# First loads reordered, decay constants made later, and modulation products moved out of the attention of a two-block transformer kernel

### Which function is being tuned?

```
sh1, sc1, gt1, sh2, sc2, gt2 = split(silu(c) @ w_mod[i] + b_mod[i])
csh1, ..., cgt2              = split(silu(c_ctx) @ w_mod[i] + b_mod[i])
h   = rmsnorm(x) * (1 + sc1) + sh1          # the context with csc1, csh1
x   = x + gt1 * mixer(h)                    # attention + fourier + convolution, merged by gates
x   = x + gt2 * experts(rmsnorm(x) * (1 + sc2) + sh2)
```

### Which lines change?

Six things are changed.

1. SP issues `cols` first, then the first tile, then `crow`, `const` and `hrow`; the copies of x and ctx go out ahead of the wait for the place of tile number 4.
2. The decay constants are made behind the first block instead of at the start, on ACT and on DVE.
3. At the start DVE scales the rows of x ahead of taking over PE's part and of making the scales; ACT waits for a new semaphore (`shift_ready`) before it writes its first columns.
4. `mod_b` is gone: the attention makes no products. Its 8 tiles join the merge, which has 36 tiles now, in 7 lots of 5, 5, 5, 6, 5, 5, 5.
5. 16 of these tiles (tiles 8 to 23 of layer 1) are multiplied with silu(c) alone: 2 products instead of 4. The lots have 16, 16, 16, 18, 16, 16 and 14 products.
6. Within a lot the tiles with 4 and with 2 products stand in turn, in places 4 and 5 in turn, each lot beginning with place 4.

```diff
+            whole = [(0, i) for i in range(12, 24)] + [(1, i) for i in range(8)]
+            alone = [(1, i) for i in range(8, 24)]
+            for j in range(DC - 1):
+                a, b = whole[(20 * j + 6) // 7:(20 * j + 26) // 7], alone[16 * j // 7:16 * (j + 1) // 7]
+                rest.append([it for pair in itertools.zip_longest(a, b) for it in pair if it])
...
-        s.mod_early = mod_items(rest[0:4], (5,))
-        rest = rest[4:]
+        s.mod_early = mod_items([(0, i) for i in range(8, 12)] if l == 0 else [], (5,))
...
-        s.mod_b = mod_items(rest[0:2], (4, 5))
...
         s.merge = [merge_item(0), merge_item(1)]
-        s.mod_b += mod_items(rest[2:8], (4, 5))
...
-            s.mods.append(mod_items(rest[8 + 4 * j:12 + 4 * j], (4, 5)))
+            s.mods.append(mod_items(rest[j] if j < len(rest) else [], (4, 5)))
...
         def _(sp_e):
-            sp_e.dma_start(const[:], w["const"]).then_inc(params_in, 16)
-            sp_e.dma_start(cols[:], w["cols"]).then_inc(params_in, 16)
-            sp_e.dma_start(hrow[:], w["hrow"].partition_broadcast(P)).then_inc(params_in, 16)
-            crow = grow[:, :, :].rearrange("p s d -> p (s d)")
-            sp_e.dma_start(crow, w["crow"].partition_broadcast(P)).then_inc(crow_in, 16)
+            sp_e.dma_start(cols[:], w["cols"]).then_inc(cols_in, 16)
...
             for it in pl.items:
+                if it is pl.items[4]:
+                    for t in range(4):
+                        src = w["x"] if t < 2 else w["ctx"]
+                        sp_e.dma_start(x[:, t, :], src[(t % 2) * P:(t % 2 + 1) * P, :]).then_inc(x_in, 16)
...
                 for old in it.before.values():
                     release(old)
-                if it is pl.items[4]:
-                    for t in range(4):
...
                 sp_e.dma_start(W(it), w[it.kind][it.l, it.i]).then_inc(weights_in[it.cut, it.at], 16)
+                if it is pl.items[0]:
+                    crow = grow[:, :, :].rearrange("p s d -> p (s d)")
+                    sp_e.dma_start(crow, w["crow"].partition_broadcast(P)).then_inc(crow_in, 16)
+                    sp_e.dma_start(const[:], w["const"]).then_inc(params_in, 16)
+                    sp_e.dma_start(hrow[:], w["hrow"].partition_broadcast(P)).then_inc(params_in, 16)
...
-            pe.wait_ge(params_in, 48)
             pe.wait_ge(cond_ready, 2)
...
+                if l == 0:
+                    pe.wait_ge(params_in, 32)
                 norm_transposes(s.norm1, XN["norm1", l], 4)
...
-            act.wait_ge(params_in, 48)
+            act.wait_ge(cols_in, 16)
...
+                if (l, which) == (0, 0):
+                    act.wait_ge(shift_ready, 1)
                 for j in range(1, DC, 2):
...
+            def merge_products(lot, b):
+
+                units = [(it, m, st) for it in lot for m in range(2)
+                         for st in range(1 if it.l == 1 and it.i >= DC else 2)]
+                for it, m, st in units[len(units) * b // BRANCH:len(units) * (b + 1) // BRANCH]:
...
                     mod_products(s.mod_a, 0, 4 * len(s.mod_a))
+                    norm_rows(0, 3, l, 0)
+                    norm_rows(3, 4, l, 0)
                     for share in s.mod_pe:
                         modulation(*share)
                     need(junk_written[1])
                 if l == 0:
                     need(scales(l, 0))
-                    norm_rows(0, 3, l, 0)
-                norm_rows(3, 4, l, 0)
+                    dve.nop().then_inc(shift_ready, 1)
+                else:
+                    norm_rows(3, 4, l, 0)
...
-                        mod_products(s.mod_b, j, j + 1)
...
-                        mod_products(s.mods[j], (0, 5, 10)[b], (5, 10, 16)[b])
+                        merge_products(s.mods[j], b)
```

More of the change, by code:

```diff
@@ L491, in build @@
         params_in = sem("params_in")
+        cols_in = sem("cols_in")
+        shift_ready = sem("shift_ready")
         x_in = sem("x_in")
@@ L1175, in _ @@
             A(grow[:, :, :], grow[:, :, :], ACT.Silu).then_inc(crow_ready, 1)
[L1177 to L1181, removed]
             def squares(a, b, before, buf):
@@ L1381, in x_columns @@
                     A(hT_b[:, jj * 512:(jj + 1) * 512], bank(g)[:, :], ACT.Copy).then_inc(ring_free[g % RING], 1)
+            v = did(A(sp[:, 0:8], C("lru_a_param", 0, 8), ACT.Abs))
+            need(v)
+            A(sp[:, 8:16], sp[:, 0:8], ACT.Exp, scale=-1.0).then_inc(sp_ready, 1)
+            act.wait_ge(sp_ready, 2)
+            A(sp[:, 24:32], sp[:, 16:24], ACT.Ln).then_inc(sp_ready, 1)
             r = pl.lru
@@ L1633, in mod_products @@
                         junk_written[st] = did(V.tensor_tensor(mods, mods, bc(bias, 2, [P, 2, 2]), ALU.add))
+            def merge_products(lot, b):
+                units = [(it, m, st) for it in lot for m in range(2)
+                         for st in range(1 if it.l == 1 and it.i >= DC else 2)]
+                for it, m, st in units[len(units) * b // BRANCH:len(units) * (b + 1) // BRANCH]:
+                    one = it.l == 1 and it.i >= DC
+                    k = m if one else st
+                    if m == 0 and st == 0:
+                        here(dve, it)
+                    need(junk_written[k])
+                    ins = V.tensor_tensor_reduce(junk[k], W(it)[:, m * D:(m + 1) * D], grow[:, st, :], 1.0, 0.0,
+                                                 ALU.mult, ALU.add, mod[:, it.l, 2 * it.i + m, st:st + 1])
+                    if m == 0 or (st == 0 and not one):
+                        junk_written[k] = did(ins)
+                        continue
+                    ins.then_inc(mod_read, 1)
+                    dve.wait_ge(mod_read, it.count)
+                    need(junk_written[0])
+                    sets = 1 if one else 2
+                    bias = C("b_mod", it.l * 6 * DC + 2 * it.i, 2)
+                    mods = mod[:, it.l, 2 * it.i:2 * it.i + 2, 0:sets]
+                    junk_written[k] = did(V.tensor_tensor(mods, mods, bc(bias, 2, [P, 2, sets]), ALU.add))
             def scales(l, which):
@@ L1639, in scales @@
                 sc = 3 * which + 1
+                n = 1 if (l, which) == (1, 1) else 2
                 return did(V.scalar_tensor_tensor(
-                    amod[:, l, which, :, :], mod[:, l, sc * DC:(sc + 1) * DC, :], 1.0,
-                    bc(C(gname, l * DC, DC), 2, [P, DC, 2]), ALU.add, ALU.mult))
+                    amod[:, l, which, :, 0:n], mod[:, l, sc * DC:(sc + 1) * DC, 0:n], 1.0,
+                    bc(C(gname, l * DC, DC), 2, [P, DC, n]), ALU.add, ALU.mult))
             def norm_rows(a, b, l, which):
@@ L2065, in _ @@
                 add_to_x(s.exp + n - 1, n - 1, ytmp)
+            dve.wait_ge(sp_ready, 1)
+            V.tensor_scalar(sp[:, 16:24], sp[:, 8:16], 1.0, None, ALU.add).then_inc(sp_ready, 1)
+            dve.wait_ge(sp_ready, 3)
+            v = did(V.tensor_scalar(sp[:, 32:40], sp[:, 16:24], 1.0, None, ALU.subtract))
+            need(v)
+            v = did(V.tensor_tensor(sp[:, 32:40], sp[:, 8:16], sp[:, 32:40], ALU.subtract))
+            need(v)
+            v = did(V.reciprocal(sp[:, 40:48], sp[:, 16:24]))
+            need(v)
+            v = did(V.tensor_tensor(sp[:, 32:40], sp[:, 32:40], sp[:, 40:48], ALU.mult))
+            need(v)
+            v = did(V.tensor_tensor(sp[:, 24:32], sp[:, 24:32], sp[:, 32:40], ALU.add))
+            need(v)
+            v = did(V.tensor_scalar(sp[:, 0:8], C("lru_a_param", 0, 8), -1.0, 0.0, ALU.mult, ALU.max))
+            need(v)
+            v = did(V.tensor_tensor(sp[:, 24:32], sp[:, 24:32], sp[:, 0:8], ALU.add))
+            need(v)
+            V.tensor_scalar(sp[:, 32:40], sp[:, 24:32], -LRU_C, None, ALU.mult)
+            V.tensor_scalar(sp[:, 40:48], sp[:, 24:32], -2.0 * LRU_C, None, ALU.mult).then_inc(sp_ready, 1)
             r = pl.lru
```

27 lines of the change are left out of this document (4 added, 23 removed).

### What did one profiled run look like?

How to read it: one execution, slowest core, us unless ns; L and a number is a source line. 1 busy time by engine, 2 the same in 40 slices (tenths; PEclk the granted TensorE clock), 3 DMA queues, 4 the chain that set the end, 5 groups by cost and what they waited for, 6 DMA issues and landing times. The chain is left out here.

```text
span 3683.8 us, 34544 instructions
## 1 busy us (share of the span) xinstructions
PE 3062.6 (83%) x9132; PEld 1634.9 (44%) x9132; DVE 2106.1 (57%) x4951; ACT 995.1 (27%) x2925; POOL 1063.4 (29%) x820
## 2 busy tenths in 40 slices
PE   7789998777777777777778997777777899988998
PEld 5454444223322332233235864223222667774776
DVE  5888824676667767677647216676675342214223
ACT  2240012333333333333323112333332310014100
POOL 0000001555555555555520003555554100000000
PEclk9899999999999999999998999999999999998999
DMA  6125624999999999999951238999999534431343
GB/s 255 69 92 210 223 85 176 421 422 422 421 421 422 422 421 422 422 419 421 422 244 60 94 142 346 421 422 422 421 422 422 200 144 154 153 138 63 137 154 114
DMA packets 133022, 1037.41 MB, mean 282 GB/s; under 512 B 14768, under 2 KB 14896, under 8 KB 16304
## 3 DMA queue, kind: packets, MB, share of 16 engines
q0 software_dynamic: 110592, 805.36, 52.6%
q1 hardware_dynamic: 22320, 230.70, 16.7%
HBM read 1034.95 MB, written 1.05 MB: 281 GB/s over the span
## 5 line engine op out<-in xcount | busy, mean ns | idle before, releaser
L985 PE MATMUL wide<-arena 128*128 128x512 f32 x2304 | 1074.2, 610 | 345.0 <-ACT arena L1367 345.0
L1544 POOL DMA_INDIRECT arena<-in_uv_tab,arena x576 | 781.9, 1358 | 640.4 <-PE wide L985 546.7
L2031 DVE CUSTOM_DVE_ANT_0 arena<-arena,xn 128x1024 f32<-128x1024 f32 x576 | 704.3, 1225 | 383.3 <-DMA arena<-in_uv_tab,arena 370.6
L985 PEld LDWEIGHTS wide<-arena 128*128 128x128 f32 x2304 | 418.5, 191 | 972.2 <-ACT arena L1367 550.3
L985 PE MATMUL wide<-hT_b,arena 128*128 128x512 f32 x768 | 360.7, 613 | 124.1 <-ACT arena L1367 124.1
L1358 ACT ACTIVATE arena<-arena 128x2 f32<-128x2 f32 x384 | 78.7, 205 | 1219.4 <-DVE arena L2031 1219.4
L1080 PE MATMUL ring<-hT_b,wbuf 128*128 128x256 f32 x1536 | 343.8, 383 | 2.4 <-ACT hT_b L1381 2.4
L1544 POOL DMA_INDIRECT hT_b<-in_uv_tab,arena x192 | 258.5, 1346 | 233.7 <-PE wide L985 186.7
L1080 PEld LDWEIGHTS ring<-hT_b,wbuf 128*128 128x128 f32 x1536 | 295.3, 192 | 62.0 <-issue 23.2
L2031 DVE CUSTOM_DVE_ANT_0 hT_b<-hT_b,xn 128x1024 f32<-128x1024 f32 x192 | 235.1, 1224 | 149.4 <-DMA hT_b<-in_uv_tab,arena 149.4
L985 PEld LDWEIGHTS wide<-hT_b,arena 128*128 128x128 f32 x768 | 140.1, 192 | 344.4 <-ACT arena L1367 202.8
(11 more groups left out here) (267 smaller groups left out, 3017.6 us busy)
## 6 DMA issues: line engine op xcount, KB each, us to landing
wbuf<-in_w_ffn SPq DMA_DIRECT2D x48, 1536.0 KB, 6.3
wbuf<-in_w_mod_rows SPq DMA_DIRECT2D x44, 1024.0 KB, 5.0
wbuf<-in_w_m SPq DMA_DIRECT2D x16, 2048.0 KB, 8.4
arena<-in_uv_tab,arena POOLq DMA_INDIRECT x576, 12.5
wbuf<-in_w_out SPq DMA_DIRECT2D x4, 2048.0 KB, 7.4
wbuf<-in_w_query SPq DMA_DIRECT2D x4, 2048.0 KB, 7.5
wbuf<-in_lru_in SPq DMA_DIRECT2D x4, 2048.0 KB, 11.6
wbuf<-in_w_a SPq DMA_DIRECT2D x4, 1344.0 KB, 12.1
```

The lines of the kernel that those rows point to most:

```text
L985: last = mm(wbank(g)[:, h * 512:(h + 1) * 512], dg[:, k % SLOTS, :], uv[k % SLOTS][:, D + h * 512:D + (h + 1) * 512], start=False, stop=False,
L1544: nc.gpsimd.indirect_dma_start(uv[k % SLOTS], None, w["uv_tab"], bass.IndirectOffsetOnAxis(ap=ixf[:, par, k:k + 1], axis=0))\
L2031: V.tensor_tensor_reduce(u, u, xn[:, t, :], 1.0, 0.0, ALU.mult, ALU.add, dots[:, par, k:k + 1]).then_inc(dot_done, 1)
```

### What were the times without the change?

| | |
|---|---|
| median of 3 runs | 3690.22 us |
| the profiled execution | 3685.56 us |
| its span | 3683.8 us |
| PE busy | 3062.6 us (83%) |
| DVE busy | 2106.1 us (57%) |
| ACT busy | 995.1 us (27%) |
| POOL busy | 1063.4 us (29%) |
| DMA, mean over the span | 282 GB/s |

### Did it help?

New time over old: 0.9940, so faster.

| | before | after |
|---|---|---|
| median of the comparison (4 runs each) | 3689.84 us | 3666.65 us |
| lowest and highest | 3687.57, 3690.50 | 3665.87, 3668.14 |
| the profiled execution | 3685.56 | 3668.14 |
| its span | 3683.8 | 3666.3 |

The ratio is 0.9940, 95% interval 0.9928 to 0.9952: 18 to 27 us faster. The kernel after was run again twice on other chips beside the kernel before: 0.9946 (0.9932 to 0.9959; 3668.12 against 3687.88 us, 5 and 21 runs) and 0.9951 (0.9937 to 0.9965; 3669.54 against 3688.93, 5 and 9 runs), so that 19 to 20 us is the better figure.

A forecast was written before the change was run, and what follows sets the result against it. DVE was taken to bound the convolution and layer 0's attention, PE the merge, and a chain of waits the start. Start -2.7, attention -15 and merge +1 gave -16.7: 3690.2 - 16.7 = 3673.5 us, range 3666 to 3682.

The forecast's parts named there:

- Attention: Layer 0's attention: a head falls from 11.06 to 9.2 us without products; eight heads gain 15 us, ends 11 and 19.
- Start: Kernel start: earlier loads and DVE's new order bring early products and the convolution 2.7 us earlier; ends 0.7 and 5.
- the order on DVE: Kernel start: scales and PE's share behind the rows of x save about 0.7 us between last product and 45.44.
- the first early tile's wait: Kernel start: the first early tile, 0.82 us late before, should be there in time, gaining 0.8 us.
- Clock: PE's transposes at the start: PE idles longer before them, yet no loss from a lower clock was charged.
- the -13.6: The forecast's sum if the 3.13 us before the columns doubled at 1.2 GHz, the start losing 0.4 instead of winning 2.7.
- Merge: Layer 0's merge: DVE falls some 7 us behind, the second output tile's slack shrinks; 1 us lost, ends 0 and 8.
- Decay constants: Second block: making them there fits into ACT's 8.30 us of idle time; 0 charged, ends 0 and 0.5.
- The reference of the sum: Whole kernel: sums made on the 3685.56 us execution, subtracted from the median 3690.22, with the same 4.66 difference assumed after.
- the place chain: Rival, merge: one load in three takes 7.2 us instead of 5.0, holding up output tiles; 3682 us, chance 0.18.
- the loads: Rival, merge: all three loads of a lot take 7.2 us, some 34 us of PE waiting; 3706 us, chance 0.05.
- the head: Rival, attention: its chain of steps keeps a head at 10.5 us, gaining 4.5 only; 3684 us, chance 0.07.

The follow-up runs named there:

- the crowded merge: Kernel after, but in each lot the second tile too lies in place 4 (places 4, 4, 4, 5, 4): 3733.58 us, 1.0117 of the kernel before.

### Why was the prediction right or wrong?

Forecast 3673.5 us, measured 3666.65, near the low end of the range. Taken step by step:

- **Attention** (-15, with heads of 9.2 us): -14.35 against the profiled execution (89.24 to 74.89), heads of 9.21. The way PE becomes the bound was right. The 9.2 is made up a little differently: PE is busy 8.9 us for each head (71.42 / 8), not 8.7, and waits about 0.3 for others, not 0.5. That DVE's time was the whole of the cost was not: half the products still cost 4.4 us by delaying the scaling.
- **Start** (-2.7): -1.95. The early products came 2.5 earlier, close to the 2.7, but partly by luck: the third tile gave 0.4 where 1.2 was charged for the loads, the order on DVE 0.8 (0.7) and the first early tile's wait 0.8 (0.8), and about 0.5 came from columns that took less time, which no term had. Why the loads gave so little stays open. The step that failed is "the convolution is its work, and what makes it begin earlier moves everything behind it": the convolution was last by only 0.57, PE's projections set the end behind that, and they gained 1.6.
- **Clock** (nothing charged): nothing was lost, as the columns began 49.46 - 46.27 = 3.19 us after the third row of x was done, 3.13 before. But the reason given for it was wrong, and that it came out was luck. The two equal rows were taken for one at each level of TensorE's clock, by the 1.00 of the earlier trace rows and the 0.50 of the earlier trace rows. PE's own rows in the kernel before, the first norm's first 16 transposes and then the second norm's 32:

```profile
47.58 3.68 PE L695 MATMUL ring<-const,xn 128*128 128x128 f32 x16 [3.75 <-DVE xn L1650]
...
552.21 3.50 PE L695 MATMUL ring<-const,xn 128*128 128x128 f32 x16 [4.78 <-DVE xn L1650]
...
556.34 2.00 PE L695 MATMUL ring<-const,xn 128*128 128x128 f32 x16 [0.63 <-DVE hT_b L1658]
```

The first 16 of the first norm take 3.68 us, as long as those that ran at 0.50 in the second norm (3.50), while the same work takes 2.00 once the clock is up. So PE stood at the lower level (1.2 GHz) in both norms. The trace's record of the clock begins at 53.64 us, and the view counts what lies ahead of that as 1.00. In the kernel after, whose record begins at 51.57 us, it is the same:

```profile
46.42 3.65 PE L700 MATMUL ring<-const,xn 128*128 128x128 f32 x16 [6.89 <-DVE xn L1665]
...
50.51 2.46 PE L700 MATMUL ring<-const,xn 128*128 128x128 f32 x16 [0.45 <-DVE hT_b L1673]
```

It idled for 6.89 us before the transposes, 3.75 in the kernel before, and that isn't what put it there: in the two runs in which PE came to them after 0.63 and 1.28 us (the rows of x ahead of the fourth tile) they took the same 3.65. So longer idling had nothing to lower. The rule of the Trainium skill's page "TensorE: Matmul & The Clock Gate", section "What's actually happening", by which an idle array falls to 1.2 GHz, was therefore not put to the test here, and the two rows don't speak against it; the -13.6 worked out by it couldn't come, as the 3.13 already was a time at the lower level. At other pauses the trace agrees with the rule, as behind the 4.48 us of waiting above (0.57). In the kernel after, the clock rises in the middle of the second 16, which take 2.46 us, and 2.89 in the kernel before: these 0.4 us are a part of the 1.6 that PE's projection gained.
- **Merge** (+1, ends 0 and 8): 0. DVE fell behind, and the output tile's margin shrank to 11.7 us, about the 13 worked out (20.2 - 7), but nothing reached PE. The same tiles in other places made the merge 60 us longer, so the margin is real, and the price beyond it is higher than the places' sum.
- **Decay constants** (0): 0, by the trace and by the run of that part alone.
- **The reference of the sum.** "I take the same difference for the kernel after" is the step that made the number miss. The sum -16.7 stands beside -16.3 at the merge's end and -17.4 between the two profiled executions. But before's median lay 4.66 above its profiled execution, and after's 1.49 below: 6.15 of the 6.85 us that the forecast missed by. Part of it was the median of three runs: over sets of 9 to 21 runs the kernel before had medians of 3687.3 to 3689.1. Part is that the profiled execution had an attention of 89.2 us where three other executions with the same 32 products showed 90.3 to 91.1, by stretches at half clock. What the rest of before's scatter is made of (3684.49 to 3695.55 in one set of ten) stays open, as only profiled executions have a trace, and both of before's lay near the low end of their sets.

Of the rivals none came: the place chain and the loads didn't reach PE, and the head took 9.21, not 10.5.

### What carries over to other kernels?

A full engine isn't the bound of a stage unless something waits for it at the stage's end: look at who waits for whom in the first steps behind it, and at what the next chain would be. Work put "for free" into another engine's steps costs latency in them long before that engine is full, so ask what stands right behind it. A sum made on one profiled execution is a difference between executions; take it off that execution's stages, and expect the medians to stand apart by what varies from run to run. Before a granted clock of 1.00 is taken as full speed, compare the time of the same instructions elsewhere: here it hid that the start's transposes ran at the lower level, and a term that rested on it came out for another reason.

### What did the runs show of the hardware?

TensorE's granted clock falls to 0.50 (1.2 GHz) behind pauses, and where it does so isn't the same from one execution to the next. The first projection of the second block, in the execution of the kernel after that is shown above:

```profile
2880.00:2886.00 6.00, 6.00 (x29) 5.28 (x29) 0.00 (x0) 0.00 (x0) 0.00 (x0) 1.00 1.02 437
```

and in its second profiled execution, the same work:

```profile
2875.00:2881.00 6.00, 6.00 (x16) 4.84 (x17) 0.00 (x0) 0.00 (x0) 0.00 (x0) 0.56 1.01 437
```

29 products in 6 us against 16, the same instructions behind the same pauses of PE, under 2 us each; the stretch up to the output product took 62.3 us in the one and 64.9 in the other. Together with the attention's 74.7 to 78.2, that is part of how one program's spans come to 3665.3, 3666.3 and 3670.1 us. The Trainium skill's page "TensorE: Matmul & The Clock Gate", section "What's actually happening", says that the number of slow products at a kernel's start differs between its runs; the traces agree, as the level rose at 51.57, 50.63 and 50.21 us in the three executions of the kernel after. The lower level also makes waits dearer than they look: in the crowded merge 45.7 us of waiting came with 16 more of PE's own time, and behind the 4.48 us above 2.6 were lost again.

The start shows the lower level too: in all fourteen profiles of this study the first norm's first 16 transposes took 3.4 to 3.7 us, where 2.00 is their time at the upper one, and the record of the clock begins, with 1.00, at 47 to 54 us.
